# First products of two stages for 128 tokens ahead of the others, and another place for the filler of the first modulation

### Which function is being tuned?

```python
cond = silu(c)
mod = cond @ mod_w[i] + mod_b[i]                 # 6 vectors of 1024 per layer
h = modulate(rmsnorm(x, g[0]), mod[0], mod[1])   # rmsnorm(x) * (1 + scale) + shift
y = diff_attention(h)            # layer 0;  mlstm_layer(h) in layer 1
x = x + mod[2] * rmsnorm(y, g[1])
h = modulate(rmsnorm(x, g[2]), mod[3], mod[4])
y = swiglu(h)                    # layer 0;  moe_swiglu(h), top 2 of 8, in layer 1
x = x + mod[5] * rmsnorm(y, g[3])
```

### What was edited?

Ahead of the feed-forward and of the mLSTM, `transposes_and_first` takes the place of `transposes_x`. It transposes tile 0 into PSUM banks 4 and 5, runs two filler products, and multiplies tile 0 by the first four weight columns (k = 0 to 3, each for 128 tokens) before it transposes tile 1; then come k = 4 to 7 of tile 0 and all of tile 1. ScalarE modulates tile 0 ahead of the squares of x instead of behind them. The gate rows move out of hT, to kT and to yw. In the first modulation the filler (four products ahead of each of the steps 1 to 3) becomes five products ahead of step 3 alone.

```diff
+        gates_at = {1: kT.rearrange("p k s -> p (k s)")[:, 0:D], 3: gate_bc}
+        gates_at[2] = yw[:, 1]
...
             def modulate(n, t, k):
-                b = ps[:, (FILLS[STAGES[n]] - 2 * TT + 2 * t) % UB]
+                b = ps[:, (FILLS[STAGES[n]] - 2 * TT + 2 * t) % UB if n == 3 or t else 4]
...
+                    if t and n < 3:
+                        act.wait_ge(gate_cols, 2 * n - 1)
+                        act.wait_ge(u_full, fills + 1)
+                        for k in range(2):
+                            modulate(n, 0, k)
+                        modulate(n, 0, 2).then_inc(low_ready, 1)
+                        modulate(n, 0, 3).then_inc(u_free, 1)
                     for c in range(2):
                         act.wait_ge(x_new, done + 2 * t + c + 1)
                         square(x[:, t, halves[c]], 2 * TT + 2 * t + c)
-                    if t:
+                    if t and n == 3:
                         act.wait_ge(u_full, fills + 1)
                         for k in range(2):
                             modulate(n, 0, k)
...
+            def transposes_and_first(n, tiles):
+                fills = [bank() for _ in range(2 * TT)]
+
+                def transpose_half(t, g):
+                    if g:
+                        pe.wait_ge(xn_late, TT * (n - 1) + t + 1)
+                    else:
+                        pe.wait_ge(xn_ready, TT * n + t + 1)
+                    for i in range(4):
+                        k = 4 * g + i
+                        ins = pe.transpose((fills[2 + g] if t else ps[:, 4 + g])[:, i * P:(i + 1) * P], xn[:, t, k * P:(k + 1) * P], ident[:])
+                    ins.then_inc(u_full, 1)
+
+                for g in range(2):
+                    transpose_half(0, g)
+                keep_busy(fills[-1], 2)
+                pe.wait_ge(low_ready, n)
+                banks = [ps[:, (u.next() - 1) % UB] for _ in range(2)]
+                weights_in = tiles()
+
+                def products(t, ks, which=range(4)):
+                    for i in which:
+                        w, column = weights_in[i]
+                        for k in ks:
+                            at = i % 2 * S + t * P
+                            ins = pe.matmul(banks[i // 2][:, at:at + P], w[:, k, column * P:(column + 1) * P],
+                                            hT[:, k, t * P:(t + 1) * P], start=(t == k == i % 2 == 0),
+                                            stop=(t == i % 2 == 1 and k == KT - 1))
+                    return ins
+
+                products(0, range(3))
+                pe.wait_ge(u_free, u.n - 4)
+                products(0, range(3, 4))
+                for g in range(2):
+                    transpose_half(1, g)
+                products(0, range(4, KT))
+                pe.wait_ge(u_free, u.n - 2)
+                for b in range(2):
+                    products(1, range(KT), range(2 * b, 2 * b + 2)).then_inc(u_full, 1)
...
             for j in range(1, EARLY):
-                keep_busy(ps[:, 5], 4)
+                if j == EARLY - 1:
+                    keep_busy(ps[:, 5], 5)
                 mod_product(j)
...
-            transposes_x(1)
-            pe.wait_ge(u_free, u.n)
+            transposes_and_first(1, first_ffn)       # gate and up, two columns each
...
-                for c in range(n // P):
+                for c in range(0 if j else 2, n // P):
...
-            transposes_x(2)
-            pe.wait_ge(u_free, u.n)
+            transposes_and_first(2, first_mlstm)     # the four columns of the first chunk
...
-                if p < IT // 2:
+                if 2 <= p < IT // 2:
                     mlstm_in(p // 2, p % 2)
...
-            gate_rows()
+            gate_rows(gates_at[1])
...
-            gate_rows()
+            gate_rows(gates_at[2])
```

More of the change, by code:

```diff
@@ L558, in trunk @@
         aT_ready = sem("aT_ready")
+        low_ready = sem("low_ready")
         v_full = sem("v_full")
@@ L958, in output_to_input @@
                     act.activation(xn[:, t, halves[0]], x[:, t, halves[0]], ACT.Copy, scale=rstd[:, t:t + 1]).then_inc(xn_ready, 1)
-                for k in range(2, 4):
-                    ins = modulate(n, 0, k)
-                ins.then_inc(u_free, 1)
+                if n == 3:
+                    for k in range(2, 4):
+                        ins = modulate(n, 0, k)
+                    ins.then_inc(u_free, 1)
                 act.wait_ge(u_full, fills + 3)
@@ L1642, in pe_program, with first_ffn @@
                 ins.then_inc(y_full, 1)
-            transposes_x(1)
-            pe.wait_ge(u_free, u.n)
-            assert u.n == FILLS["ffn"], u.n
+            def first_ffn():
+                wg, wu = [slot_up(chunk(m, 0) % SLOTS) for m in ("gate", "up")]
+                return [(wg, 0), (wu, 0), (wg, 1), (wu, 1)]
+            transposes_and_first(1, first_ffn)
+            assert u.n == FILLS["ffn"] + 2, u.n
             pe.wait_ge(t_free, 3)
@@ L1707, in pe_program, with first_mlstm @@
                 ins.then_inc(seven_full, 1)
-            transposes_x(2)
-            pe.wait_ge(u_free, u.n)
+            def first_mlstm():
+                w = slot_up(chunk("mlstm_in", 0) % SLOTS)
+                return [(w, c) for c in range(4)]
+            transposes_and_first(2, first_mlstm)
+            assert u.n == FILLS["x_m"] + 2, u.n
             def mlstm_in(j, g):
@@ L2673, in gate @@
                 y = squared[2 * t + c] if n == 2 else ps[:, 4 + 2 * t + c]
-                return dve.tensor_tensor(gated[:, t, halves[c]], y, gate_bc[:, halves[c]], ALU.mult)
+                return dve.tensor_tensor(gated[:, t, halves[c]], y, gates_at[n][:, halves[c]], ALU.mult)
             def sum_rows(first, after):
@@ L2730, in modulate @@
                     for k in ks:
-                        ins = dve.tensor_scalar(hT[:, k, t * P:(t + 1) * P], ps[:, (fills + 2 * t + 1) % UB, (k - 4) * P:(k - 3) * P],
+                        b = ps[:, (fills + 2 * t + 1) % UB if n == 3 or t else 5]
+                        ins = dve.tensor_scalar(hT[:, k, t * P:(t + 1) * P], b[:, (k - 4) * P:(k - 3) * P],
                                                 mul_c[:, n, k:k + 1], modc[:, layer, 24 * i + k:24 * i + k + 1], ALU.mult, ALU.add)
```

### Where does the old version spend its time?

How to read it: one execution, slowest core, us unless ns; L and a number is a source line. 1 busy time by engine, 2 the same in 40 slices (tenths; PEclk the granted TensorE clock), 3 DMA queues, 4 the chain that set the end, 5 groups by cost and what they waited for, 6 DMA issues and landing times.

```text
span 1510.9 us, 21423 instructions
## 1 busy us (share of the span) xinstructions
PE 1450.6 (96%) x9472; PEld 1078.7 (71%) x9472; DVE 452.4 (30%) x912; ACT 149.2 (10%) x374; POOL 38.5 (3%) x89
## 2 busy tenths in 40 slices
PE   6999999999999999999999999999999999999996
PEld 4865588885478876443349988897676789897963
DVE  1378524457556455151220110101102300001022
ACT  2015200000021211031000000000000000000000
POOL 1000100000011000010000000000000000000000
PEclk9999999999999999999999999999999999999999
DMA  9996628959343200859999999999999999999996
GB/s 372 379 351 223 222 80 323 366 199 389 119 168 111 79 34 1 325 225 409 415 412 412 412 414 406 410 412 412 409 404 409 412 411 412 403 404 384 411 399 257
DMA packets 129012, 483.35 MB, mean 320 GB/s; under 512 B 4242, under 2 KB 6699, under 8 KB 113555
## 3 DMA queue, kind: packets, MB, share of 16 engines
q1 hardware_dynamic: 127936, 481.32, 81.0%
q10 hardware_dynamic: 978, 0.61, 0.2%
HBM read 480.86 MB, written 1.05 MB: 319 GB/s over the span
## 4 chain that ended last, share of the span: by engine, by line
PE 88%; DMA 5%; DVE 3%; issue 1%; ACT 1%; SPq 1%; POOL 1%; ACTq 0%; POOLq 0%; DVEq 0%
PE ps L1464 21%; PE ps L2164 17%; PE ps L2249 10%; PE ps L2188 7%; PE ps L1672 4%; PE ps L1451 4%; PE ps L2274 3%; PE ps L2146 3%; PE ps L1955 3%; PE ps L1594 2%; DMA ring<-in_moe_w_gate 2%; PE ps L2042 2%; DMA ring<-in_moe_w_down 2%; DMA ring<-in_moe_w_up 1%; PE ps L1548 1%
## 5 line engine op out<-in xcount | busy, mean ns | idle before, releaser
L1464 PE MATMUL ps<-hT,ring 128*128 128x256 f32 x1456 | 320.0, 380 | 1.1 <-issue 0.8
L1464 PEld LDWEIGHTS ps<-hT,ring 128*128 128x128 f32 x1456 | 274.9, 190 | 42.7 <-issue 4.7
L2164 PE MATMUL ps<-arena,ring 128*128 128x208 f32 (+1 forms) x1536 | 252.8, 327 | 5.3 <-DMA ring<-in_moe_w_up 2.7
L2164 PEld LDWEIGHTS ps<-arena,ring 128*128 128x128 f32 x1536 | 249.5, 196 | 10.5 <-issue 4.8
L2249 PEld LDWEIGHTS ps<-arena,ring 128*128 128x128 f32 x896 | 145.5, 190 | 3.3 <-issue 3.3
L2249 PE MATMUL ps<-arena,ring 128*128 128x208 f32 (+1 forms) x896 | 147.5, 326 | 0.0
L2188 PE MATMUL ps<-ring,arena 128*32 128x256 f32 (+1 forms) x1728 | 128.9, 404 | 1.3 <-DVE arena L3259 0.9
L2188 PEld LDWEIGHTS ps<-ring,arena 128*32 128x32 f32 (+1 forms) x1728 | 63.8, 113 | 59.6 <-issue 29.7
L2603 DVE SCALAR_TENSOR_TENSOR yw<-ring,cond,yw 128x1024 f32<-128x1024 f32 x70 | 89.8, 1284 | 2.6
L3281 DVE TENSOR_TENSOR arena<-arena,ps 128x512 f32<-128x512 f32 (+1 forms) x39 | 23.1, 604 | 220.2 <-PE ps L2274 124.9
L2274 PE MATMUL ps<-ring,arena 128*32 128x256 f32 (+1 forms) x1008 | 76.7, 404 | 5.9 <-issue 4.6
(11 more groups left out here) (399 smaller groups left out, 1255.8 us busy)
## 6 DMA issues: line engine op xcount, KB each, us to landing
ring<-in_moe_w_down SPq DMA_DIRECT2D x56, 2048.0 KB, 19.0
ring<-in_moe_w_gate SPq DMA_DIRECT2D x55, 2048.0 KB, 19.5
ring<-in_moe_w_up SPq DMA_DIRECT2D x55, 2048.0 KB, 19.4
ring<-in_mod_w SPq DMA_DIRECT2D x24, 2048.0 KB, 12.6
ring<-in_mlstm_w_in SPq DMA_DIRECT2D x8, 2048.0 KB, 8.1
ring<-in_attn_w_in SPq DMA_DIRECT2D x6, 2048.0 KB, 20.8
ring<-in_ffn_w_gate SPq DMA_DIRECT2D x5, 2048.0 KB, 12.8
ring<-in_ffn_w_up SPq DMA_DIRECT2D x5, 2048.0 KB, 13.9
```

Source lines behind the costliest of these rows:

```text
L1464: ins = pe.matmul(dst, w[:, k, c * P:(c + 1) * P], hT[:, k, :], start=(k == 0), stop=(k == KT - 1))
L2164: ins = pe.matmul(ps[:, fill % UB, ft % 2 * S:ft % 2 * S + w], weights_in[:, i, first:first + 2 * P - 1:2], xq[:, k, BASE:BASE + w], start ...
```

### How fast was the old version?

| | |
|---|---|
| time, median of 3 | 1513.93 us (1513.37 to 1516.4) |
| profiled execution | 1512.62 us, span 1510.9 us |
| PE busy | 1450.6 us, 96% of the span |
| PEld busy | 1078.7 us, 71% |
| DVE busy | 452.4 us, 30% |
| ACT busy | 149.2 us, 10% |
| HBM | 319 GB/s over the span |

### Did it help?

The edit saved 0.8% of the run time.

| | before | after |
|---|---|---|
| time, median | 1514.46 us | 1502.13 us (1501.37 to 1502.92) |
| ratio | | 0.992, 95% interval 0.9908 to 0.9932 |
| span of the profiled execution | 1510.9 us | 1500.0 us |
| PE busy | 1450.6 us | 1442.1 us |

The kernel is 12.3 us faster by the medians, and the interval of the ratio is 10.3 to 13.9 us. Executions of one kernel differ too: beside the experiments the kernel before ran 19 times, at 1511.51 to 1516.39 us with a median of 1513.61 us. PE is busy for less time at the same work, since filler counts as busy.

What follows compares the result with a forecast made beforehand. TensorE was taken to bound the kernel at all three places. Gains of 4.2 us in the first modulation and 5.0 us at each of two boundaries sum to 14.2 us: 1513.9 - 14.2 = 1499.7 us, range 1495.0 to 1507.0.

Steps and rivals of the forecast that it cites:

- First modulation: Ahead of the second to fourth modulation products: less filler shortens the chain by 4.9 us, of which weight landings leave 4.2 us.
- Products of the first 128 tokens in the gap: Behind attention and behind the feed-forward: 3.5 us of products fit into the gap ahead of the second tile's transposes.
- Start right behind the transposes: At the boundaries: the other 10.6 us of products start at 188.25 instead of 189.71 us behind attention, gaining 1.46 us.
- ScalarE and VectorE not later: At the boundaries: neither engine gets later, as the moved modulations fall into its waits; no size of its own.
- The gain carries to the end: After the three places: later loads start from slots TensorE frees, so all 14.2 us reach the end.
- The way to slower, a lower clock without the filler: First products of both stages at half speed for some 10 us each, giving 1519.7 us; slower had chance 0.05.

### Why was the prediction right, and where it was off?

The time fell by 12.3 us to 1502.13 us; forecast were 14.2 us less, 1499.7 us in a range of 1495 to 1507. The way of the change and its three places were right, and the largest cause is at the two boundaries: while the second 128 tokens are normalised, TensorE now multiplies the first 128 instead of filler. The lead of TensorE over the kernel before, read from both timelines, grows by 2.97 us in the first modulation, by 4.6 us behind attention and by 4.6 to 4.7 us behind the feed-forward; forecast were 4.2, 5.0 and 5.0 us.

- **First modulation: forecast 4.2 us, measured 2.97 us. This is the step that failed.** It took 4.9 us of filler off the chain (4.7 us by the chain of waits, where the first of the two fillers taken away is 2.58 us long and not 2.78) and 0.7 us off that for the weights, whose landing it put at 27 us for the fourth modulation chunk and 32 us for attention, from a sum of bytes. It had TensorE ask for them at 28 and 32 us, so by its own times there was next to nothing to take off. TensorE waited for them until 28.6 and 33.95 us. The trace records the landing of each of these loads in 16 parts: 15 parts of the modulation chunk landed between 26.81 and 27.38 us and the last one at 28.58 us; 14 parts of the attention chunk landed between 32.17 and 32.73 us and the other two at 33.86 and 33.95 us. So the sum of bytes was about right for most of each load, and TensorE waited for the last parts, which came 1.2 us behind. The trace of the kernel before has this too (15 parts by 27.39 us and the last at 28.74, 15 by 32.80 and the last at 34.13). Why these parts come later is not shown. By 28.6 and 33.95 us, 10.38 and 12.50 MB had been moved, 0.8 MB more than the 9.6 and 11.7 MB of all loads up to and including these, so a part of the loads behind them was already there. That the weights and no longer the filler set the pace is shown by a run without any filler in the first modulation: the fourth product started at 28.59 us instead of 28.62, and the time was 1501.55 us. With the old filler put back the kernel took 1505.04 us, 2.9 us more.
- **Products of the first 128 tokens in the gap: forecast 3.5 us a boundary, shown 3.4 us.** With these products moved behind the second tile's transposes, and filler in the gap again, the kernel took 1508.31 us, 6.2 us more by the medians, and each boundary got 3.4 us longer in the trace. In the changed kernel they do hold back the second transposes a little (184.54 us, 6.04 us behind the first ones, against 5.79 us before).
- **Start right behind the transposes: forecast 1.46 us, 1.2 us left in that same run.** A part of the difference is that the split products are somewhat dearer: the four columns took 14.3 us in 128 instructions for 128 tokens (185.27 to 199.57 us), against 13.9 us in 64 for 256.
- **ScalarE and VectorE not later: held, and it is needed.** ScalarE modulates tile 0, the first 128 tokens, from 179.29 to 180.79 us, and the first square that waits for x starts at 181.15 us. With that modulation behind the squares, as the kernel before has it, the products of tile 0 waited 2.81 and 3.60 us for ScalarE, the boundaries got 2.8 and 4.4 us longer and the kernel took 1509.66 us.
- **The gain carries to the end: held in the medians, not wholly in the two traces.** 12.2 us of lead stand behind the feed-forward and at 580 us. At 875 us, where both kernels wait 1.9 us for weights of the experts, it is 12.0 us, so the loads had moved ahead with TensorE. The medians differ by 12.3 us, but the two traced executions by 10.9 us: right behind that wait 128 instructions took 24.46 us in the changed kernel, at a granted clock of 0.66 in the first 5 us, and 22.78 us at 1.00 in the kernel before. They also took 22.78 us in the run with the products moved behind the transposes and in the run with ScalarE's old order, so no run ties this loss to the change.
- **The way to slower, a lower clock without the filler: it did not come, but the mechanism is real.** In the changed kernel the granted clock is 1.00 at both boundaries. Products stand there in place of filler, and TensorE idles for 0.75 us at most between the first transposes and the end of the four columns. In the kernel before, with two filler products instead of six and nothing in their place, TensorE idled for 3.47 and 4.26 us, the clock fell to 0.60 (mean of the 5 us from 185), the following eight transposes took 1.97 instead of 1.09 us, and the kernel was slower, ratio 1.0017 (1.0007 to 1.0026). The length of a wait does not tell by itself: the 1.9 us wait at 875 us was followed by 0.66 in one execution and by 1.00 in the other, and with ScalarE's old order 2.81 us of waiting left the clock at 1.00 and 3.60 us took it to 0.78. The Trainium skill (TensorE: Matmul & The Clock Gate, Part 1, What's actually happening) says that the array's clock is gated by how busy TensorE has been recently, and that activity releases it; the windows with the long waits agree. One window does not show it: in the run with ScalarE's old order the clock was 0.72 in the 5 us from 65 us, behind 20 small transposes, with TensorE busy throughout.

The run with two filler products instead of six also rules out that the boundaries gained by shorter filler alone: its second transposes started at 187.09 us, where those of the kernel before started at 187.16.

### What carries over to other kernels?

Filler that holds the clock marks a gap in which real work is free, if a part of the next stage's input is ready: look for the engine whose order keeps that part back, here ScalarE. Taking filler away pays only down to the next wait: in the first modulation weights stood behind it, and the last 3.5 us less of it only uncovered that wait. With nothing in its place it can also cost the clock, as at the boundaries. For when weights land, take the landing of a load's last part from a trace; a sum of the bytes ahead of it was 1.6 and 2 us too early here.

### What was not expected of the hardware?

- The 16 parts of a 2 MB load did not land together: the last one or two came 1.2 us behind the others (28.58 against 27.38 us, 33.95 against 32.73 us). By then 0.8 MB more had been moved than that load and all asked for ahead of it hold (10.38 MB against 9.6, 12.50 against 11.7).
- A wait of 4.10 us in the first modulation took the clock to 0.68 of the next stretch and cost 0.5 us at the first product of attention, which does not show in the time; waits of 3.47 and 4.26 us at the boundaries, with at least 27 us of products behind each, cost about 2.6 us in all.
- Traces of kernels that do the same work at a place can differ in the clock there: 128 instructions behind the wait of 1.9 us at 875 us took 24.46 us in one trace and 22.78 us in three others, and 64 instructions at 64 us took 15.77 us in one and 14.08 us in the changed kernel.
